# Differential and neighbour attention on a clock of product quarters, two maps or heads a unit

**Profile.** The page is one execution under the profiler, slowest core; times in us unless marked ns, Lnnn a source line. Parts: engine busy times, 40 slices in busy tenths (PEclk is TensorE's granted clock), DMA queues, the critical chain, the costliest instruction groups (busy, mean ns, idle before and its releaser), DMA issues. The chain is left out here.

```text
span 3870.1 us, 49764 instructions
## 1 busy us (share of the span) xinstructions
PE 3326.2 (86%) x19880; PEld 2942.7 (76%) x19880; DVE 1729.1 (45%) x3474; ACT 1199.7 (31%) x2324; POOL 341.6 (9%) x250
## 2 busy tenths in 40 slices
PE   7999996888787768877788997999997898979997
PEld 6888886787666568766677696888886787877776
DVE  5555554444667644354544334323334444343333
ACT  3333332453333236233333223121122333222222
POOL 0000000000444400000000010101101000011111
PEclk9999998999998889989899787999998888589999
DMA  4222220312555532210011001221121000012322
GB/s 133 66 66 58 66 60 31 93 66 79 158 158 138 148 110 66 80 35 25 25 31 43 15 29 33 68 63 58 60 80 34 17 17 17 0 42 87 98 85 79
DMA packets 400629, 253.20 MB, mean 65 GB/s; under 512 B 22289, under 2 KB 385937, under 8 KB 400401
## 3 DMA queue, kind: packets, MB, share of 16 engines
q1 hardware_dynamic: 399760, 246.36, 21.7%
q0 software_dynamic: 640, 3.67, 0.3%
HBM read 247.89 MB, written 2.10 MB: 65 GB/s over the span
## 5 line engine op out<-in xcount | busy, mean ns | idle before, releaser
L341 DVE TENSOR_TENSOR slab_lo<-raw,slab_hi 128x1536 fp32r<-128x1536 f32 (+2 forms) x276 | 435.1, 1591 | 448.3 <-ACT slab_hi L334 447.7
L376 PE MATMUL proj<-slab_hi,hx_hi 128*128 128x384 f32 (+1 forms) x1664 | 595.2, 358 | 32.5 <-DVE o_lo L465 10.4
L377 PE MATMUL proj<-slab_lo,hx_hi 128*128 128x384 f32 (+1 forms) x1664 | 566.0, 340 | 0.0
L378 PE MATMUL proj<-slab_hi,hx_lo 128*128 128x384 f32 (+1 forms) x1664 | 564.5, 339 | 0.0
L334 ACT ACTIVATE slab_hi<-raw 128x1536 fp32r<-128x1536 f32 (+2 forms) x276 | 348.7, 1289 | 410.9 <-PE scores L378 220.5
L376 PEld LDWEIGHTS proj<-slab_hi,hx_hi 128*128 128x128 f32 x1664 | 331.2, 199 | 41.3 <-DVE o_lo L465 10.9
L377 PEld LDWEIGHTS proj<-slab_lo,hx_hi 128*128 128x128 f32 x1664 | 330.8, 199 | 0.6
L378 PEld LDWEIGHTS proj<-slab_hi,hx_lo 128*128 128x128 f32 x1664 | 328.6, 197 | 0.0
L376 PE MATMUL proj<-hx_hi,slab_hi 128*128 128x512 f32 x480 | 200.7, 418 | 3.3 <-DVE hx_lo L436 1.8
L377 PE MATMUL proj<-hx_lo,slab_hi 128*128 128x512 f32 x480 | 192.1, 400 | 0.0
L378 PE MATMUL proj<-hx_hi,slab_lo 128*128 128x512 f32 x480 | 191.9, 400 | 0.0
(11 more groups left out here) (519 smaller groups left out, 7240.0 us busy)
## 6 DMA issues: line engine op xcount, KB each, us to landing
raw<-in_ada_w SPq DMA_DIRECT2D x96, 512.0 KB, 4.2
raw<-in_ffn_w SPq DMA_DIRECT2D x176, 256.0 KB, 3.4
raw<-in_w_in_a SPq DMA_DIRECT2D x146, 256.0 KB, 3.5
raw<-in_ffn_w SPq DMA_DIRECT2D x24, 768.0 KB, 5.3
raw<-in_w_in_b SPq DMA_DIRECT2D x50, 256.0 KB, 3.7
raw<-in_w_in_ab SPq DMA_DIRECT2D x48, 256.0 KB, 3.5
raw<-in_w_in_a SPq DMA_DIRECT2D x10, 768.0 KB, 5.1
raw<-in_w_in_b SPq DMA_DIRECT2D x10, 768.0 KB, 4.7
```

The costliest lines, as they stand in the source:

```text
L341: e.tensor_tensor(lo, src, hi.bitcast(F32), ALU.subtract).then_inc(*s_lo.up())
L376: e.matmul(dst, lh, rh, start=first, stop=False)
L377: e.matmul(dst, lh, rl, start=False, stop=False)
L378: return e.matmul(dst, ll, rh, start=False, stop=last)
```

**Old kernel.**

| what | value |
|---|---|
| time, median of 3 runs | 3881.29 us |
| profiled execution, its own time | 3871.83 us |
| its span in the trace | 3870.1 us |
| TensorE busy (matmul) | 3326.2 us, 86% |
| TensorE weight loads | 2942.7 us, 76% |
| VectorE busy | 1729.1 us, 45% |
| ScalarE busy | 1199.7 us, 31% |
| mean granted TensorE clock | 0.907 |

**Reference program.**

```python
def diff_attend(q, k, v, lam_val):
    s = jnp.einsum('bqhd,bnhd->bhqn', q, k).astype(jnp.float32) * (HEAD_DIM_2 ** -0.5)
    p = jax.nn.softmax(s, axis=-1).reshape(B, DIFF_HEADS, 2, Q, -1)
    p = p[:, :, 0] - lam_val * p[:, :, 1]
    return jnp.einsum('bhqn,bnhd->bqhd', p.astype(v.dtype), v)

def mixer_ab(h_x, h_c, w_in, ...):
    aq_x, bq_x, ak_x, av_x, bk_x, bv_x = jnp.split(h_x @ w_in, cuts, axis=-1)   # and the same of h_c
    a_x = block_sweep(lambda qb, start: diff_attend(qb, k_all, v_all, lam_val), aq_xh)
    a_x = diff_out(a_x, sub_g, lam_init)          # rmsnorm of each 128-wide head
    b_x = neighbourhood_attention(bq_x, bk_x, bv_x, bk_c, bv_c, rpb)
    # context rows: the same, over the 256 context rows only, without bias
    out_x = jnp.concatenate([a_x, b_x], axis=-1) @ w_out
```

**Change tried.** Each product is cut into four quarters and the stage becomes one loop over these quarters, `CLOCK`, of 26 + 4 * 48 steps, with one attention unit every four. A neighbour unit is now a row tile of both heads of a slab (48 units in all, before 24 + 48). A unit's scores go to the two score buffers, with the matmuls of the two row halves alternating; at the same step follows the weighed sum of the unit before; the probabilities are transposed three steps later, into the score buffers. `probs` and `probsT` now hold the two maps or heads, so that nothing of them is double; `ring` has two buffers in place of three. ScalarE copies out all of a differential unit's transposes; before, VectorE copied the first four blocks. The squares of the sub-norm are taken per unit on ScalarE with an accumulated sum, and the norm's scaling is applied after the differential part. Each of the two heads has its own bias table.

```diff
-        ring = loc("ring", [P, 3, 2 * HD])
+        ring = loc("ring", [P, 2, 2 * HD])
-        second = loc("second", [P, 14 * GRID_W])
+        table = [loc(f"table{i}", [P, 14 * GRID_W]) for i in range(2)]
+        def scored_at(g):
+            return (g - 25) // 4 if g >= 25 and (g - 25) % 4 == 0 else None
+        def turned_at(g):
+            return (g - 28) // 4 if g >= 28 and (g - 28) % 4 == 0 and (g - 28) // 4 < UNITS else None
+        CLOCK = range(26 + 4 * UNITS)
...
         def pe(e):
+            for g in CLOCK:
+                p, i, quarter = g // 4, g // 4 % NTC, g % 4
+                if p < 8 * NTC:
...
+                    for k in range(2 * quarter, 2 * quarter + 2):
+                        t = mm3(e, proj_ps[p % 2][:, 0:384], (ah(k), al(k)), (wh[:, k, :], wl[:, k, :]), k == 0, k == KD - 1)
...
+                n = turned_at(g)
+                if n is not None:
+                    w = NTC if wide(n) else NC
+                    if n < DIFF:
+                        e.wait_ge(*s_join.at(n + 1))
+                    else:
+                        e.wait_ge(*s_ex.at(2 * n + 2))
+                    for c in range(w):
+                        t = e.transpose(score_ps[0][:, of(c)], probs[0][:, of(c)], ident[:, :])
+                    t.then_inc(*s_pt1.up())
+                    if n >= DIFF:
+                        for c in range(w):
+                            t = e.transpose(score_ps[1][:, of(c)], probs[1][:, of(c)], ident[:, :])
+                        t.then_inc(*s_pt2.up())
+                n = scored_at(g)
+                if n is not None and n < UNITS:
...
+                    if n:
+                        e.wait_ge(*s_pe1.at(n))
+                    if SECOND(n):
+                        e.wait_ge(*s_pe2.at(SECOND(n)))
+                    for c0 in range(0, w, 512):
+                        cw = min(512, w - c0)
+                        for a in range(2):
+                            t = e.matmul(score_ps[a][:, c0:c0 + cw], qkT[b][half(a), 0, of(i)], qkT[b][half(a), 1, k0 + c0:k0 + c0 + cw],
+                                         start=True, stop=True)
...
+                if n is not None and n:
+                    n -= 1
...
+                    for a in range(1 if n < DIFF else 2):
+                        cols = slice(0, HD) if n < DIFF else half(a)
+                        for c in range(w):
+                            t = e.matmul(out_ps[:, cols], probsT[a][:, of(c)], vN[b][:, k0 + c, cols], start=(c == 0), stop=(c == w - 1))
+                    t.then_inc(*s_pv.up())
...
         def act(e):
...
+                n = scored_at(g)
+                if n is not None:
+                    if n < UNITS:
+                        exponentials(n, 0)
+                    if n < DIFF:
+                        exponentials(n, 1)
+                    if n:
+                        weighed(n - 1)
+                    if DIFF <= n < UNITS:
+                        exponentials(n, 1)
...
         def dve(e):
+            def biased(n):
...
+                for a in range(2):
...
+                    e.scalar_tensor_tensor(probs[a][:, 0:512], score_ps[a][:, 0:512], SC, table[a][:, o:o + S], ALU.mult, ALU.add)
+                    e.tensor_scalar(probs[a][:, 512:768], score_ps[a][:, 512:768], SC, None, ALU.mult).then_inc(*s_srd.up())
+                    e.wait_ge(*s_srd.at(2 * (NT * pair + i) + a + 1))
+                    step(e, e.reduce_max(stats[:, 0:1], probs[a][:, 0:768], AX.X))
+                    e.tensor_scalar(stats[:, 1:2], stats[:, 0:1], -1.0, None, ALU.mult).then_inc(*s_nm.up())
```

More of the change, by code:

```diff
@@ L154, in build @@
     csT = sb("csT", [P, KD, 2])
-    adab = sb("adab", [P, 2, 6 * KD])
     mod = sb("mod", [P, 2, 6, KD, 2])
@@ L1520, in mix_ab @@
         probsT = [loc(f"probsT{i}", [P, NTC * P]) for i in range(2)]
-        second = loc("second", [P, 14 * GRID_W])
-        norm_scratch = second[:, 0:NTC * HD].rearrange("p (i c) -> p i c", c=HD)
-        tmp = loc("tmp", [P, 2 * HD])
-        lamv = tmp[:, :].rearrange("p (a c) -> p a c", a=4)
+        table = [loc(f"table{i}", [P, 14 * GRID_W]) for i in range(2)]
+        tmp = table[1][:, 0:2 * HD]
+        lamv = tmp.rearrange("p (a c) -> p a c", a=4)
         lam = loc("lam", [P, 4])
@@ L1528, in mix_ab, with tile_turned_at @@
         SC = HD2 ** -0.5
[L1529 to L1534, removed]
-        of = lambda c: slice(c * P, (c + 1) * P)
[L1537 to L1547, removed]
+        n_ss, n_tmp = nstat(0, 4 * NTC), nstat(24, 12 * NTC)
+        DIFF, UNITS = 4 * NTC, 8 * NTC
+        NORMS = 5 * NTC + 1
+        of = lambda c: slice(c * P, (c + 1) * P)
+        half = lambda a: slice(a * HD2, (a + 1) * HD2)
+        wide = lambda n: n % NTC < NT
+        WIDE = lambda n: NT * ((n - DIFF) // NTC) + min(n % NTC, NT) if n > DIFF else 0
+        SECOND = lambda n: max(0, n - DIFF)
+        def scored_at(g):
+            return (g - 25) // 4 if g >= 25 and (g - 25) % 4 == 0 else None
+        def turned_at(g):
+            return (g - 28) // 4 if g >= 28 and (g - 28) % 4 == 0 and (g - 28) // 4 < UNITS else None
+        def tile_turned_at(g):
+            if 24 <= g <= 32 * NTC and g % 24 == 0:
+                return g // 4 - 1
+            p = (g - 7) // 4
+            return p if g >= 7 and (g - 7) % 4 == 0 and p % NTC < NTC - 1 and p < 8 * NTC else None
+        CLOCK = range(26 + 4 * UNITS)
         def sp(e):
@@ L1553, in pe @@
         def pe(e):
[L1554 to L1628, removed]
@@ new lines, in pe @@
+            for g in CLOCK:
+                p, i, quarter = g // 4, g // 4 % NTC, g % 4
+                if p < 8 * NTC:
+                    if g % 24 == 0:
+                        wh, wl = pe_slab(e, "ab")
+                    if quarter == 0 and p >= 2:
+                        e.wait_ge(*s_evac.at(p - 1))
+                    ah, al = tile_of(i)
+                    for k in range(2 * quarter, 2 * quarter + 2):
+                        t = mm3(e, proj_ps[p % 2][:, 0:384], (ah(k), al(k)), (wh[:, k, :], wl[:, k, :]), k == 0, k == KD - 1)
+                    if quarter == 3:
+                        t.then_inc(*s_prod.up())
+                m = tile_turned_at(g)
+                if m is not None:
+                    if m < DIFF and m % NTC < NT:
+                        e.wait_ge(*s_rot.at(NT * (m // NTC) + m % NTC + 1))
+                    else:
+                        e.wait_ge(*s_evac.at(m + 1))
+                    if m:
+                        e.wait_ge(*s_qke.at(m))
+                    for c in range(2):
+                        t = e.transpose(tr_ps[:, of(c)], ring[:, m % 2, of(c)], ident[:, :])
+                    t.then_inc(*s_qkt.up())
+                n = turned_at(g)
[3 more added lines that the diff above has]
+                        e.wait_ge(*s_join.at(n + 1))
+                    else:
+                        e.wait_ge(*s_ex.at(2 * n + 2))
[8 more added lines that the diff above has]
+                if n is not None and n < UNITS:
+                    b, i = n // NTC % 2, n % NTC
+                    k0, w = (0, NTC * P) if wide(n) else (S, CTX)
+                    e.wait_ge(*s_qke.at(NTC * (n // NTC + 1)))
+                    if n:
[7 more added lines that the diff above has]
+                                         start=True, stop=True)
+                            if c0 + cw == w:
+                                t.then_inc(*s_sc.up())
+                if n is not None and n:
+                    n -= 1
+                    b = n // NTC % 2
+                    k0, w = (0, NTC) if wide(n) else (NT, NC)
+                    e.wait_ge(*s_pe1.at(n + 1))
+                    if SECOND(n + 1):
+                        e.wait_ge(*s_pe2.at(SECOND(n + 1)))
+                    if n:
+                        e.wait_ge(*s_fin.at(n))
+                    for a in range(1 if n < DIFF else 2):
[3 more added lines that the diff above has]
+                    t.then_inc(*s_pv.up())
@@ L1632, in act @@
             e.activation(lam[:, 0:2], lam[:, 0:2], ACT.Exp).then_inc(*s_lame.up())
[L1634 to L1658, removed]
-                        wide = i < NT
-                        w = NTC * P if wide else CTX
-                        stats = ustat(t)
-                        if piece == "T" and wide:
-                            e.wait_ge(*s_pt2.at(WIDE(t + 1)))
-                            if t >= 2:
-                                e.wait_ge(*s_pv.at(t - 1))
-                            e.activation(probsT[t % 2][:, 512:768], score_ps[t % 2][:, 768:1024], ACT.Copy).then_inc(*s_pe2.up())
-                        if piece == "X" and u < 4:
-                            if u and v == 1:
-                                sub_squares(u - 1)
-                            e.wait_ge(*s_nm.at(2 * t + 1))
-                            if t >= 2:
-                                e.wait_ge(*s_pt1.at(t - 1))
-                                e.wait_ge(*s_pt2.at(WIDE(t - 1)))
```

(218 more changed lines are left out.)

9 lines of the change are left out of this document (1 added, 8 removed).

**Estimate beforehand.** The stage's first two stretches were taken to lose 58 and 30 us to waits, the last to be TensorE's at the low clock; 3881 - 43 - 37 + 12 = 3813 us, range 3785 to 3855.

**Effect.** The kernel now needs 3.3% less time.

The changed kernel takes 3752.77 us (median of 4 runs, 3749.46 to 3760.6) beside 3882.68 us for the kernel before (4 runs): ratio 0.9671, 95% interval 0.965 to 0.9692, some 130 us less. The forecast was 3813 us, with a range from 3785 to 3855: the direction was right, but the 68 us forecast are only about half of the 130 that came.

The account below looks back on a forecast made before the run.

Parts of the forecast that it names:

- Scores: Attention stage: differential part gains no TensorE work; wide neighbour pairs save about 1.5 us, narrow 0.5, 21 us under products.
- Waits of the differential part: Differential stretch, 1700 to 1955 us: TensorE's 58 us of idle time expected to fall to about 20.
- The clock in the differential stretch: Differential stretch, granted clock 0.87 before: a busier TensorE array expected to get back a few us of clock.
- the term of 43: Differential stretch, 1700 to 1955 us: less idle time and a few us of clock together, -43 us.
- Neighbour part under products: Neighbour stretch with products, 1955 to 2178 us: 21 us of scores and 16 us of idle time, -37 us.
- The last stretch: Last 63.5 us, without products: six units become one chain, about 12.5 us each against 10.6 for two heads, +12 us.
- The way to slower: Single buffers make 42 units under products wait 2 us more, plus the tail's 12: about 3975 us; slower, chance 0.05.
- Range: Whole kernel: 3785 to 3855 us around 3813; chance of faster by over 0.2% put at 0.92.

**Why the prediction was right in direction and short by half.**

Main cause of the outcome: TensorE no longer meets the softmax of a unit before about a product's worth of other matmuls has gone by, nor one that stands behind the sub-norm (the norm of the differential heads, on VectorE), so that it hardly waits and keeps its full clock. In the differential stretch its idle time fell from 57.8 to 11.1 us and the clock rose from 0.87 to 1.00. Three runs show it. Putting the transposes of each unit two product quarters nearer to its scores, in the changed kernel, made it 83 us slower, against the 130 us that the change won. Spacing the attention pieces of the old kernel evenly, with nothing else changed, took 30.8 us off its differential stretch; taking the sub-norm out of the units' way as well made that 49.5 of the 65.7 us. The pairing of neighbour heads in the two row halves is worth 18 us between the traces and about 26 by the ratios.

The forecast had 68 us and 130 came. Of the 62 us between, 22.7 lie in the differential stretch, 12.8 in the neighbour stretch under products, 9.6 in the last stretch, 9.3 outside the stage, and 7.5 are the step from the two traces to the medians.

- *Scores.* The forecast said that differential maps had run side by side already and gain nothing, and that neighbour pairs save 1.5 us a wide and 0.5 us a narrow unit, 21 us under the products. Right in mechanism: eight records take 1.56 us for a pair, and 2.82 us when both heads are put in one row half. Slightly large in size: the difference is 1.3 us a wide unit, and with both heads in one half TensorE was busy 16.1 us longer under the products and the stretch 12.4 us. The Trainium skill, in TensorEngine Tiling (Array Packing), section Key Properties, says that tiles operate independently and can run matmuls in parallel; this trace agrees, 1.56 us against 2.82 us.
- *Waits of the differential part.* The forecast had 58 us of idle time fall to about 20. It fell to 11.1 us. The estimate behind it, three quarters and the weighed sum about 4.7 us against a chain of 4.8 us, was sound: half of the units wait, 12 of 24, at most 1.5 us. What it did not read is where the 58 us came from: unit 1's scores right behind unit 0's (3.4 to 4.6 us each slab) and the sub-norm of the slab before on VectorE ahead of the maxima (6.7 to 9.0 us, the longest waits). With both taken away in the old kernel, and its buffers left alone, the stretch went from 258.3 to 208.8 us.
- *The clock in the differential stretch, the step that failed.* The forecast let "a busier array" get back "a few us of clock", and had 43 us for the clock and the waits together: 38 of idle time, so about 5 of clock. The clock gave 19.0 us in the differential stretch (busy 200.55 to 181.55 us for the same work, clock 0.87 to 1.00) and idle time 46.7, so that the term of 43 measured 65.7. It was mis-sized, most of all in the clock. The trace before told of it: six waits of 4.5 us or more are each followed by scores of 2.94 us in place of 1.57, so that these six groups alone lose 8.2 us, more than the few us of the term.
- *Neighbour part under products.* Forecast 37 us, measured 45.6, and 49.8 like for like, since one product of 4.2 us more now stands in this stretch. Idle time gave 21.7 us, forecast as 16. Busy time gave 23.9 us, or 28.1 without that product, forecast as 21. That 23.9 is near 21 is in part luck: the pairing, for which the 21 stood, accounts for 16.1 of it by the run with both heads in one half, and no run isolates the rest; the clock went from 0.96 to 1.00. How much of the 21.7 us each part of the new order brings was not isolated either; the transposes moved two quarters towards the scores cost 30.7 us in this stretch.
- *The last stretch.* Forecast 12 us slower, measured 2.4 (67.3 to 69.7). The mechanism is as forecast: without products the six units are one chain, a wide one takes 13.64 us from scores to scores, and the second exponential waits for the evacuation behind a weighed sum of 5.38 us:

```profile
2071.54 5.38 PE L1629 MATMUL outp<-ab_v,ab_probsT 128*128 128x64 f32 x24
...
2075.85 0.15 DVE L1734 TENSOR_SCALAR stat<-stat 128x1 f32<-128x1 f32 x1
2076.96 0.52 ACT L1649 ACTIVATE s_y<-outp,stat 128x64 f32<-128x64 f32 x2 [2.02 <-PE outp L1629]
2077.37 0.93 ACT L1658 ACTIVATE ab_probs<-ab_probs,stat 128x768 f32<-128x768 f32 x1
2078.45 1.54 PE L1595 MATMUL scores<-ident,ab_probs 128*128 128x128 f32 x6 [1.52 <-ACT ab_probs L1658]
```

  The size was off on both sides: 11.6 us a unit where 12.5 was forecast, since the first wide unit takes 10.95 us and the last two, narrow ones, 9.3 and 8.5; and it was 11.2 us for two heads before, where 10.6 was taken from a window that began 3.5 us inside the stretch.
- *The way to slower.* The forecast feared that with single buffers each unit waits for its own chain, 2 us more a unit, with VectorE's other work ahead of the maxima. The mechanism is there but small: 18 of the 42 units under products wait, 17.6 us in all, at most 1.8. It came to the 2 us only when the fill was taken away, with the transposes one quarter behind the scores: 24 waits, 50.7 us in all, in the differential stretch.
- *Range.* The stage got 113.1 us shorter on the trace, against 68 forecast. The forecast had no term for the other stages, which gave 9.3 us more on the traces. The change does not touch them, and these 9.3 us are not shown to be its doing: over the profiled executions of the six kernels, all with the same instructions there, the stage began between 1660.6 and 1666.3 us, and from its end to the end of the program it took 1620.3 to 1628.3 us. The kernel before alone took 3866.07 to 3886.32 us over seven executions, the fastest at a granted clock of 0.909, the slowest at 0.903.

**What to carry to other kernels.**

In an in-order queue that mixes bulk work with a latency chain, measure the chain (here 4.8 us from the first maximum to the transposes) and put that much bulk between its ends, at every unit and across the boundaries of slabs. Look at the worst place of the schedule, not at its average: eight waits held 42.2 of the 58 us. Price a wait of TensorE with what the clock takes after it, by comparing a matmul group behind the wait with the same group elsewhere; and look for bookkeeping of the unit before that stands on another engine ahead of the next unit's first step.

**What the runs showed of the hardware that was not expected.**

The granted clock of the differential stretch went with TensorE's waits. The table has the kernels by what was changed:

| kernel | idle, us | longest wait, us | granted clock |
|---|---|---|---|
| before | 57.8 | 9.0 | 0.87 |
| changed, transposes two quarters nearer | 50.7 | 3.6 | 0.95 |
| before, spaced | 36.6 | 6.7 | 0.93 |
| before, spaced, sub-norm moved | 25.3 | 2.1 | 0.98 |
| changed | 11.1 | 1.5 | 1.00 |

It is not idle time alone: 50.7 us spread over 24 waits of at most 3.6 us left a higher clock than 36.6 us with waits of up to 6.7 us. The mean is made of two levels, scores of 1.57 us at 2.4 GHz and of 2.94 us at 1.2 GHz. In the kernel before, the scores behind all six waits of 4.5 us and more ran at the low one; behind waits of 3.42 and 2.08 us they took 1.87 and 2.38 us. A single short wait does not settle it: in the spaced kernel unit 0's scores waited 2.1 us in each slab and took 2.94 us once and 1.57 to 1.59 us three times. The Trainium skill, in TensorE: Matmul & The Clock Gate, section What's actually happening, says that "the default state is throttled, and activity releases the throttle", with two states; the trace agrees on the two states, in these two durations of the same group, and no run here shows which of them is the default.

Row halves run side by side in either order of issue. Before, a differential unit issued map 0's two matmuls and then map 1's, in 1.57 us; after, they alternate, in 1.56 us. The alternation that the change brings to the differential part is worth nothing measurable. Two neighbour heads cost 1.55 us each with their scores apart in the queue, 1.56 us for both when they stand together in two halves, and 2.82 us together in one half.
